# The output bias moved from matmuls to accumulating DMAs, with new orders of the first and last tile

## The edit

- The ninth matmul goes. In tile 1, VectorE writes the product b_out * gate / alpha into all 128 rows of `bpre` (bf16), and in each tile GpSimd issues, behind the first window sum, four DMAs that add `bpre` to the x just loaded; `residual` waits for these in place of the loads.
- The output weights are fetched before tile 0 and folded between other work of tile 1; the x of subtile 8 gets a buffer of its own (`x8`) and is loaded early.
- Tile 0 makes two of the four transposes of tile 1 before zb, and the statistics come last. Tile 1 does u ahead of the pointwise matmul.
- In tiles 1 to 6, VectorE takes the convolution's outputs and the first residual between the pooled outputs.
- The last tile puts two output groups of the tile before and the statistics ahead of za and zb, and ends the layer norm of the tile before later.

```diff
@@ order of TensorE's groups (PSUM banks follow it) @@
+        if k == 1:
+            order += [("u", k, j) for j in range(4)]
         if k > 0:
             order += [("pw", b, j) for j in range(4)] + [("gl", b, j) for j in range(4)]
+        if k != 1:
+            order += [("u", k, j) for j in range(4)]
         if k < NT - 1:
-            order += [(kind, k, j) for kind in ("u", "za", "zb", "cv") for j in range(4)]
+            order += [(kind, k, j) for kind in ("za", "zb", "cv") for j in range(4)]
...
         else:
-            order += [(kind, k, j) for kind in ("u", "cv", "za") for j in range(4)]
-            order += [("st", k, 0)]
-            order += [("zb", k, j) for j in range(4)]
-            order += [("op", b, i) for i in range(6)]
+            order += [("cv", k, j) for j in range(4)]
+            order += [("op", b, 0), ("op", b, 1), ("st", k, 0)]
+            order += [(kind, k, j) for kind in ("za", "zb") for j in range(4)]
+            order += [("op", b, i) for i in range(2, 6)]
...
@@ buffers @@
-        bprow = sb("bprow", [128, D], BF16)
+        bpre = sb("bpre", [128, D], BF16)
...
+        x8 = gpbt[:, D:2 * D]
...
@@ out_proj (TensorE) @@
-                    e.matmul(bk[:], lhsT=lhs, rhs=wout[:, kc, h * 512:(h + 1) * 512], start=(kc == 0), stop=False)
-                e.matmul(bk[:], lhsT=onesbf[:], rhs=bprow[:, h * 512:(h + 1) * 512],
-                         start=False, stop=True).then_inc(S["op"], 1)
+                    ins = e.matmul(bk[:], lhsT=lhs, rhs=wout[:, kc, h * 512:(h + 1) * 512],
+                                   start=(kc == 0), stop=(kc == 7))
+                ins.then_inc(S["op"], 1)
...
@@ TensorE, the tiles @@
                 if k < NT - 1:
                     for j in range(4):
                         in_proj("za", k, j, 4 + j)
+                    if k == 0:
+                        transposes(1, 0)
+                        transposes(1, 1)
                     for j in range(4):
                         in_proj("zb", k, j, 16 + j)
                     for i in range(4):
                         conv(k, i)
                     if k == 0:
-                        transposes(1, 0)
-                        transposes(1, 1)
-                        stats(k)
                         transposes(1, 2)
                         transposes(1, 3)
+                        stats(k)
...
                 else:
                     for i in range(4):
                         conv(k, i)
+                    out_proj(b, 0)
+                    out_proj(b, 1)
+                    stats(k)
                     for j in range(4):
                         in_proj("za", k, j, 4 + j)
-                    stats(k)
                     for j in range(4):
                         in_proj("zb", k, j, 16 + j)
-                    for i in range(6):
+                    for i in range(2, 6):
                         out_proj(b, i)
...
@@ VectorE, the tiles @@
+                    if k == 1:
+                        for kc in range(4):
+                            fold(kc)
                     stats_x(nx + 3)
...
+                    pooled_out(k, 0)
+                    if k == 1:
+                        fold(4)
+                        fold(5)
+                    pooled_out(k, 1)
+                    if k == 1:
+                        fold(6)
+                        fold(7)
+                    conv_out(k, 0)
+                    conv_out(k, 1)
+                    pooled_out(k, 2)
+                    conv_out(k, 2)
+                    conv_out(k, 3)
+                    residual(b, 0)
+                    pooled_out(k, 3)
+                    residual(b, 1)
+                    conv_norm(k)
                     for i in range(2, 8):
                         residual(b, i)
...
@@ VectorE, gate_row @@
-                    e.tensor_tensor(out=bprow[0:1, h * 512:(h + 1) * 512], in0=gate[0:1, h * 512:(h + 1) * 512],
-                                    in1=boutst[0:1, h * 512:(h + 1) * 512], op=ALU.mult).then_inc(S["bprow"], 1)
+                    e.scalar_tensor_tensor(out=bpre[:, h * 512:(h + 1) * 512], in0=gate[:, h * 512:(h + 1) * 512],
+                                           scalar=1.0 / ALPHA, in1=boutst[:, h * 512:(h + 1) * 512],
+                                           op0=ALU.mult, op1=ALU.mult).then_inc(S["bpre"], 1)
...
@@ GpSimd @@
+            def add_bias(n):
+
+                ft, _, _, _, _, _, sem, cnt, _, _ = fslot(n)
+                if n == 0:
+                    e.wait_ge(S["bpre"], 2)
+                e.wait_ge(S[sem], cnt)
+                e.dma_start(out=ft, in_=bpre[:], accum_op=ALU.add).then_inc(S[biased(n)[0]], 16)
+
...
+
+            e.wait_ge(S["mod"], 1)
+            for kc in range(8):
+                e.dma_start(out=wout[:, kc, :], in_=w_out[kc * 128:(kc + 1) * 128, :]).then_inc(S["d_wout"], 16)
             for k in range(NT):
...
                 window_sums(k, 0)
+                if b >= 0:
+                    for n in range(4 * b, 4 * b + 4):
+                        add_bias(n)
                 if more and k > 0:
                     rs_x(nx + 2)
                     rs_x(nx + 3)
                 window_sums(k, 1)
+                if not more:
+                    rs_f(4 * b)
+                    affine(4 * b)
                 window_sums(k, 2)
-                if k == 0:
-                    rs_x(nx + 3)
                 window_sums(k, 3)
...
-                    e.wait_ge(S["d_cn"], 128)
-                    for kc in range(8):
-                        e.dma_start(out=wout[:, kc, :],
-                                    in_=w_out[kc * 128:(kc + 1) * 128, :]).then_inc(S["d_wout"], 16)
...
             b = NT - 1
+            for n in range(4 * b, 4 * b + 3):
+                add_bias(n)
+            rs_f(4 * (b - 1) + 1)
+            affine(4 * (b - 1) + 1)
+            add_bias(4 * b + 3)
+            rs_f(4 * (b - 1) + 2)
+            affine(4 * (b - 1) + 2)
             rs_f(4 * (b - 1) + 3)
-            affine(4 * (b - 1) + 2)
             affine(4 * (b - 1) + 3)
             affine(4 * b)
             affine(4 * b + 1)
```

More of the change, by code:

```diff
@@ L53 @@
     "csq", "std", "lnv", "f_std", "fin",
-    "init", "bzero", "repi", "wconv", "bmask", "modcol", "rep", "gate", "bprow", "fold", "htm", "l_mv", "l_nm",
+    "init", "repi", "wconv", "bmask", "modcol", "rep", "gate", "bpre", "fold", "htm", "htv", "l_mv", "l_nm",
     "pooled", "cvo", "var", "rstd", "cnorm", "vh", "v", "yb", "ya", "opev", "f_mv", "f_nm", "timesg", "affd",
@@ L168, in build_nc @@
         xin = [sb("xin%d" % i, [128, D], F32) for i in range(3)]
-        lstat = sb("lstat", [128, 3, 17], F32)
-        lst = [lstat[:, i, 0:12].rearrange("p (a b) -> p a b", b=6) for i in range(3)]
-        lmv, lve, lrs, lnm = [[lstat[:, i, c:c + n] for i in range(3)]
+        lstat = sb("lstat", [128, 4, 17], F32)
+        lst = [lstat[:, i, 0:12].rearrange("p (a b) -> p a b", b=6) for i in range(4)]
+        lmv, lve, lrs, lnm = [[lstat[:, i, c:c + n] for i in range(4)]
                               for c, n in ((12, 2), (14, 1), (15, 1), (16, 1))]
@@ L204, in yak, with sigk @@
             return ya if k < NT - 1 else yal
+        def sigk(k):
+            return ya if k == 1 else sig
         cbf = arena[:, 5, :].rearrange("p (g t) -> p g t", t=NV)
@@ L246, in build_nc @@
         wg = fball[:].rearrange("p a b -> p (a b)").bitcast(BF16).rearrange("p (c n) -> p c n", n=D)
+        x8 = gpbt[:, D:2 * D]
         gate = gpbt[:, 0:D]
-        boutst = gpbt[0:1, D:2 * D]
+        boutst = gpbt[:, D:2 * D]
         def xslot(n):
@@ L255, in xslot @@
                 return fbuf[r], fst[r], fmv[r], fve[r], frs[r], fnm[r], "d_xf%d" % r, 16, None
-            m = n if n < 3 else n - 2
+            if n == 8:
+                return x8, lst[3], lmv[3], lve[3], lrs[3], lnm[3], "d_x8", 16, None
+            m = n if n < 3 else n - 2 if n < 8 else n - 3
             r = m % 3
-            last = None if m < 3 else n - 5 if m < 6 else n - 3
+            last = None if m < 3 else n - 5 if m < 6 else n - 4 if m < 9 else n - 3
             sem, cnt = ("d_xs%d" % r, 16) if m // 3 == 1 else ("d_xin%d" % r, 16 * max(1, m // 3))
@@ L274, in fslot, with biased @@
                     "d_l3", 16, "d_stl3", n - NF)
+        def biased(n):
+            return ("d_b%d" % (n % NF), 16 * (n // NF + 1)) if n < 4 * (NT - 1) else ("d_bl%d" % (n % 4), 16)
         def sp(e):
@@ L345, in sp @@
                 load_x(n)
+            e.wait_ge(S["d_win3"], 16)
+            load_x(8)
             for k in range(NT):
@@ L349, in sp @@
                 to_phases(k)
-                if k + 1 < NT:
+                if 0 < k < NT - 1:
                     load_x(nx + 3)
@@ L367, in sp @@
                     e.dma_start(out=gate, in_=rows[0:1, :].broadcast_to([128, D])).then_inc(S["d_brow"], 16)
-                    e.dma_start(out=boutst, in_=rows[1:2, :]).then_inc(S["d_bout"], 16)
+                    e.wait_ge(S["xn"], 9)
```

(129 more changed lines are left out.)

## The computation

```python
for _ in range(DEPTH):                                   # DEPTH = 1
    mod = jax.nn.silu(c) @ w_ada + b_ada
    shift, scale, gate = jnp.split(mod, 3, axis=-1)
    h = layer_norm(x) * (1.0 + scale[:, None, :]) + shift[:, None, :]
    proj = h @ w_in + b_in
    u_a, z_a, glu_b, z_b = proj[..., :o1], proj[..., o1:o2], proj[..., o2:o3], proj[..., o3:]   # 512, 512, 1024, 512

    pooled = causal_multiscale_pool(u_a)                 # trailing means over 2, 4, 8, 16 tokens, minus the token
    y_a = jnp.einsum("bsgc,gcd->bsgd", pooled, w_pool) + b_pool
    y_a = y_a.reshape(y_a.shape[0], y_a.shape[1], D_POOL) * ls_pool * jax.nn.silu(z_a)

    v = glu_b[..., :D_CONV] * jax.nn.sigmoid(glu_b[..., D_CONV:])
    v = causal_depthwise_conv(v, w_dw, b_dw)             # 31 taps
    v = jax.nn.silu(layer_norm(v) * ln_conv_g + ln_conv_b)
    y_b = (v @ w_pw + b_pw) * jax.nn.silu(z_b)

    y = jnp.concatenate([y_a, y_b], axis=-1) @ w_out + b_out
    x = layer_norm(DEEPNORM_ALPHA * x + gate[:, None, :] * y) * ln_post_g + ln_post_b   # DEEPNORM_ALPHA = 2 ** 0.25
```

## Baseline

| what | us |
|---|---|
| time, median of 3 runs (range) | 598.45 (597.96 to 599.91) |
| the profiled execution's own time | 600.44 |
| its span on the slowest core | 598.5 |
| spans of the eight cores | 590.7 to 598.5 |
| TensorE busy | 517.6 (86%) |
| VectorE busy | 364.7 (61%) |
| GpSimd busy | 327.1 (55%) |
| ScalarE busy | 291.7 (49%) |

### Profiler output for the unedited kernel

How to read it: one execution, slowest core, us unless ns; L and a number is a source line. 1 busy time by engine, 2 the same in 40 slices (tenths; PEclk the granted TensorE clock), 3 DMA queues, 4 the chain that set the end, 5 groups by cost and what they waited for, 6 DMA issues and landing times.

```text
span 598.5 us, 12346 instructions; the slowest of 8 cores (590.7 to 598.5 us)
## 1 busy us (share of the span) xinstructions
PE 517.6 (86%) x4121; PEld 266.5 (45%) x4121; DVE 364.7 (61%) x560; ACT 291.7 (49%) x389; POOL 327.1 (55%) x360
## 2 busy tenths in 40 slices
PE   0048996999799989999899999999899999999990
PEld 0043435444454455444544454446444464455440
DVE  3885635286887515871568428761787257626887
ACT  3333348436247267456448256626744654616430
POOL 6300252316537962487437861797158754871696
PEclk9999999899799999999899999999899999999996
DMA  8999999597632594338722590259133542272224
GB/s 157 201 168 176 204 235 175 80 169 249 93 76 81 148 251 64 70 85 233 179 37 80 154 297 13 60 159 302 37 70 103 218 72 40 97 294 56 83 85 160
DMA packets 68175, 82.48 MB, mean 138 GB/s; under 512 B 29937, under 2 KB 52081, under 8 KB 67986
## 3 DMA queue, kind: packets, MB, share of 16 engines
q1 hardware_dynamic: 57794, 64.46, 40.0%
q0 software_dynamic: 10320, 17.24, 17.8%
HBM read 64.57 MB, written 16.78 MB: 136 GB/s over the span
## 4 chain that ended last, share of the span: by engine, by line
PE 34%; POOL 18%; DMA 12%; issue 10%; DVE 10%; ACT 8%; SPq 6%; DVEq 1%; POOLq 0%; ACTq 0%
PE pF L420 20%; PE pF L488 9%; DMA win<-w_in 6%; POOL fball L1172 4%; SPq L339 3%; POOL scr L1144 3%; DMA xin<-x 3%; POOL fball L1174 3%; POOL scr L1148 2%; DVE wout L950 2%; ACT arena L654 2%; SPq L325 2%; PE pF L465 2%; ACT hT L612 2%; DMA arena<-arena 2%
## 5 line engine op out<-in xcount | busy, mean ns | idle before, releaser
L420 PE MATMUL pF<-hT,win 128*128 128x512 bf16 x1280 | 284.3, 383 | 11.6 <-DMA win<-w_in 5.5
L420 PEld LDWEIGHTS pF<-hT,win 128*128 128x128 bf16 x1280 | 125.6, 99 | 165.8 <-issue 19.8
L488 PE MATMUL pF<-wout,arena 128*128 128x512 bf16 x448 | 109.8, 389 | 4.4 <-DVE wout L950 4.4
L854 DVE SCALAR_TENSOR_TENSOR arena<-scr,ubuf 128x512 bf16<-128x512 f32 x32 | 22.1, 692 | 106.8 <-POOL scr L1156 35.8
L590 ACT ACTIVATE xn<-xin,lstat 128x1024 bf16<-128x1024 f32 x30 | 37.1, 1242 | 72.9 <-POOL lstat L1123 71.3
L1172 POOL TENSOR_TENSOR fball<-fball,gpbt 128x1024 f32<-128x1024 f32 x28 | 65.8, 2350 | 10.7 <-ACT fball L661 10.7
L488 PEld LDWEIGHTS pF<-wout,arena 128*128 128x128 bf16 x448 | 44.0, 100 | 57.5 <-issue 9.9
L1174 POOL TENSOR_TENSOR fball<-fball,gpbt 128x1024 f32<-128x1024 f32 x28 | 65.9, 2355 | 4.0
L1129 POOL TENSOR_SCALAR fstat<-fstat 128x1 f32<-128x1 f32 x28 | 6.2, 222 | 102.4 <-DVE fstat L904 101.1
L814 DVE SCALAR_TENSOR_TENSOR vsrc<-pF,colt,arena 128x512 bf16<-128x512 f32 x32 | 35.4, 1144 | 36.0 <-ACT arena L619 27.0
L1144 POOL TENSOR_TENSOR scr<-ubuf 128x527 f32<-128x527 f32 x32 | 35.8, 1117 | 33.5 <-DVE arena L854 17.0
(11 more groups left out here) (138 smaller groups left out, 680.1 us busy)
## 6 DMA issues: line engine op xcount, KB each, us to landing
xin<-x SPq DMA_DIRECT2D x30, 512.0 KB, 8.9
fball<-x SPq DMA_DIRECT2D x30, 512.0 KB, 7.3
y<-fball SPq DMA_DIRECT2D x28, 512.0 KB, 2.8
win<-w_in POOLq DMA_DIRECT2D x5, 1024.0 KB, 48.3
v<-vsrc SPq DMA_DIRECT2D x64, 68.0 KB, 2.8
arena<-arena SPq DMA_DIRECT2D x64, 64.0 KB, 2.4
wout<-w_ada POOLq DMA_DIRECT2D x4, 512.0 KB, 18.3
arena<-w_ada POOLq DMA_DIRECT2D x4, 512.0 KB, 28.7
```

The source lines that it names most:

```text
L420: ins = e.matmul(bk[:], lhsT=win[:, kc, m * 128:(m + 1) * 128], rhs=hT[:, kc, :], start=(kc == 0), stop=(kc == 7))
L488: e.matmul(bk[:], lhsT=lhs, rhs=wout[:, kc, h * 512:(h + 1) * 512], start=(kc == 0), stop=False)
```

## On the chip

Change in run time: +11.4%.

The changed kernel takes 667.64 us (median of four runs, 667.32 to 670.48) against 599.18 us (597.96 to 601.11) of the kernel before in the same session: a ratio of 1.1137, 95% interval 1.1101 to 1.1172. It is slower by 68 us. The profiled execution's span is 665.8 us.

What follows compares the result with a forecast made beforehand. TensorE was taken to set the time from the second tile on. From 598.45 us, 11.8 us for removed matmuls and 3.5 us for new orders were subtracted, with GpSimd's stand mostly hidden: 583 us, range 573 to 593.

Steps and rivals of the forecast that it cites:

- the gain of the new orders: Earlier convolution statistics and earlier folding of the output weights: half a microsecond for each of seven tiles, 3.5 us won.
- The stand of GpSimd: Before the adds, GpSimd waits for the residual's loads until about 351 us, shifting later work about 7 us, mostly hidden.
- The removed matmuls: Output projection: 56 of 64 bias matmuls at 0.21 us each give 11.8 us; the last eight, in the tail, nothing.
- The other side of the forecast: Stand and DMA landing not hidden: 3 us late in each of seven tiles, 21 us lost, 604 us; slower 0.11.

## Review

### Why the prediction was wrong

It forecast 583 us, a gain of 15 us; the change lost 68 us. Two steps failed, and a third term, the gain of the new orders, came out with the other sign.

**The stand of GpSimd was seen, put too short, and wrongly called hidden. This is the main cause.** The prediction said that GpSimd would stand about 7 us before the adds, until the residual's x is loaded, and that VectorE's new order and eight PSUM banks would hide most of it. GpSimd stood 12.7 us in the tile looked at (350.4 to 363.1 us): a good 9 us of waits and four issues of about 0.9 us. The 7 us were counted from GpSimd's second window sum at 343.98 us; but the statistics that now wait come right behind the first, which ended at 340.06 us in the kernel before, so the same rows give over 11 us. GpSimd waits for itself there: the buffers are loaded anew only after its own scaling of the last rows and their stores. That scaling ended at 349.41 us, and SyncE issued the four loads from 349.96 us on, behind those stores. Behind the stand, in GpSimd's queue, are the statistics of two rows of x; ScalarE's norm waits for these, and in ScalarE's queue the copies of u1, u2 and u3 out of PSUM come behind that norm.

None of it was hidden: on the slowest core GpSimd's stands in tiles 2 to 6 sum to 64.9 us, and TensorE stood 66.3 us in the same five tiles for the copy of u. The kernel before had little to hide it with. Its TensorE also did 72 matmuls in a row and then needed the bank of u1; on the slowest core, in the tile shown, it waited 0.75 us for that copy:

```profile
327.47 15.70 PE L420 MATMUL pF<-hT,win 128*128 128x512 bf16 x72 [0.20 <-DVE arena L823]
343.92 5.34 PE L420 MATMUL pF<-hT,win 128*128 128x512 bf16 x24 [0.75 <-ACT ubuf L626]
```

That wait came in two of the five tiles on this core and on no other. But on the six cores whose records of these matmuls are complete, the copy of u1 ended never more than 2.3 us before the matmul that needs its bank, so about 2 us was all that the banks could have hidden. With the waits kept and the adds left out, the stretch from the convolution of tile 1 to that of tile 6 still took 366.9 us (median of the cores), against 318.5 us with neither and 372.8 us in the changed kernel: the waits alone make 48.4 of those 54.3 us. With the adds put into the kernel before and its orders untouched, the ratio was 1.1378, so the loss needs none of the new orders.

The Trainium skill ("DMA: Bandwidth & Descriptors", SWDGE vs HWDGE vs iDMA) states that an add during a DMA can be issued by GpSimd only. By it the add, and with it the wait for its load, can stand in no queue but GpSimd's; no run here tried another. The same page of the Trainium skill, under "Rules for kernel authors", advises to issue a DMA early, compute, and wait on its semaphore late. The runs agree: the kernel before waited for these loads late, in VectorE's queue at the residual, and the change moved the wait to right behind GpSimd's first window sum, where with the adds left out it still held GpSimd for 8.3 to 12.8 us in each of the tiles 2 to 6.

**The removed matmuls were not worth their length.** The prediction took 56 of the 64 matmuls at 0.21 us each, 11.8 us, because TensorE was busy for 26.81 of 30 us and the chain of waits ran through it. With the new orders and no bias at all the ratio to the kernel before was 1.0092 (1.0061 to 1.0123), with the new orders and the matmuls 1.0121 (1.0074 to 1.0168): the two overlap, and the five tiles took 318.5 against 319.2 us. TensorE is nearly full, but it is not alone. On the slowest core of the kernel without a bias the chain that ended last goes round once a tile through GpSimd, ScalarE, the transposes and VectorE, and TensorE's part in the round is 24 input matmuls, 5.36 us; no output matmul is in it. The time of the matmuls mostly became waits: from 150 to 515 us TensorE's waits went from 9.7 to 17.1 us (medians of the cores), those for ScalarE's sigmoid from 3.2 to 8.0 us. The chain of the kernel before had hinted at it: TensorE has only 34% of it over the span, and between 150 and 470 us it left TensorE three times, for 60, 44 and 18 us, to come back no more after that. First the page's line, then rows of the second time (start us, us, what):

```profile
PE 34%; POOL 18%; DMA 12%; issue 10%; DVE 10%; ACT 8%; SPq 6%; DVEq 1%; POOLq 0%; ACTq 0%
...
309.14 6.92 PE pF L420 x32
...
320.19 2.36 POOL fball L1172
...
339.00 1.06 POOL scr L1144
...
340.52 0.92 POOL lstat L1121
...
343.10 0.68 ACT ubuf L626
...
360.33 1.09 PE pF L451 x32
```

The prediction quoted TensorE's part of the chain and took it for the whole. On the slowest core of the kernel before, the chain spent 52.5 us in groups of the output projection, about 30 of the 56, so by its own chain the matmuls were worth some 30 x 0.21 = 6 us and not 11.8 (an estimate from these rows). With the new orders less of it lay there, 0 to 27 us on the eight cores of the kernel without a bias against 20 to 64 in the kernel before; what the matmuls cost under the old orders was not run.

**The new orders lost, in one place.** They were counted as 3.5 us won. With the bias by matmul again they lost 1.2%. With only the last tile put back into its old order, the same kernel took 592.0 us, 1.1% less than the kernel before, and the stretch from the last convolution to the end fell from 84.1 to 72.4 us (72.6 in the kernel before). So the other orders are good for more than was counted, and the last tile's order costs 11.7 us. Which of its parts does so was not separated. In its trace VectorE takes the pooled outputs behind two residuals, and GpSimd's window sums, which wait for these, come late: the last of them ends 36 us after the convolution's first matmul, against 15 us with the old order.

**What the adds themselves cost** is the rest: in the last tile VectorE waited 13.0 us in one piece for the landing of an add, and the stretch from the last convolution to the end took 94.6 us where waits without adds took 84.0. Moving the adds behind the fourth window sum in tiles 1 to 6 did not rescue them: TensorE's wait for u went to 2.4 us, but VectorE then stood 54.7 us for their landing, and the kernel still lost 6.2%. Whether there is a place for the adds where both waits vanish was not tried.

The account of the 68 us, from the medians of the cores: 48.4 us of waits and 5.9 us of adds (a rough split) from the convolution of tile 1 to that of tile 6, less 1.9 us of orders and matmuls there; 11.3 us of order, 0.1 us of waits and 10.6 us of adds from the last convolution on; and 5.7 and 2.3 us won before the convolution of tile 1 and between the last two convolutions. That gives 66.4 us.

The other side of the forecast, GpSimd's stand not hidden and 604 us, had the mechanism right and its size wrong: it counted 3 us a tile, where waits and adds cost 10.9 us in each of the five tiles (54.3 / 5).

### What to carry to other kernels

An instruction that waits is to be priced by what stands behind it in its queue, through every engine that follows in order, and not by its own length; banks hide it only as far as the trace before shows them free ahead of their next use, here by 2.3 us at most. An engine that is busy for nine tenths need not be what sets the period: follow the chain over several tiles, and if it leaves that engine for most of a tile, work taken from the engine may give back next to nothing. A change made of several parts is best run as parts: here the good part, new orders without the last tile's, was worth 1.1%, and was buried under the losses of the others.

### What the runs showed of the hardware

An accumulating DMA from SBUF to SBUF (128x1024, bf16 added to f32) held GpSimd for 0.86 us at its issue and landed a median of 8.2 us later (4.7 to 11.1) in the changed kernel.

The hole in TensorE's work cost more than its length. From 350 to 366 us the mean granted clock was 0.72, a mixture of the levels 1.2 and 2.4 GHz, where TensorE was busy for 3.56 of 16 us, and 0.70 in the 8 us after that. The 24 matmuls behind the hole then took 7.46 us; in the kernel before the same 24, behind a wait of 0.75 us and at a granted clock of 1.00, took 5.34 us.

```profile
350.00:366.00 16.00, 3.56 (x17) 1.41 (x15) 0.69 (x1) 1.43 (x2) 6.06 (x11) 0.72 0.93 262
366.00:374.00 8.00, 7.47 (x31) 3.06 (x32) 0.69 (x1) 7.97 (x12) 5.30 (x5) 0.70 0.88 259
```
